# Sums over channels as products on halves and quarters of the TensorE array

### What is the reference?

```python
# D: latent norms over 256 and 128 channels
q  = (rms_norm(cq, qa_g) @ qb_w)
kv = (rms_norm(ckv, kva_g) @ kvb_w)
# B: within a chunk, scores[t, s] = sum over k of q_t k_s decay(t, s); the case s == t is "the tree's diagonal"
scores = jnp.einsum('bhtk,bhsk,bhtsk->bhts', qt, kt, decay)
o_intra = jnp.einsum('bhts,bhsv->bhtv', scores, vt)
# B: norm of each head's 64 channels
o = rms_norm(o, norm_g.reshape(B_HEADS, B_DV))
# C: norm of each group's 128 channels
y = rms_norm(y * zg, norm_g.reshape(C_GROUPS, e * C_HEADDIM))

def rms_norm(x, g, eps=NORM_EPS):
    xf = x.astype(jnp.float32)
    return xf * lax.rsqrt(jnp.mean(jnp.square(xf), axis=-1, keepdims=True) + eps) * g
```

### What does the change do?

Each sum used to fill the whole array. Now ones of 64 columns write only 64 partitions, and several sums are placed side by side:

- Latent norms: the sums for q (two products of 128 channels) go to partitions 0 to 63 of bank 2, the sum for kv to partitions 64 to 127 of the same bank; bank 3 is no longer used here.
- Tree's diagonal and squares of B (head_sums): four products of 64 rows by 64 columns, each on its own quarter of the array, into halves of two banks.
- Squares of C: two products of 64 columns into the two halves of bank 4; bank 5 is no longer used here.

Each sum now lies on 64 partitions only, so whoever reads it does so twice, once for each half of the output partitions: four instructions on 64 partitions where there were two on 128. The matmul instructions are 6 before and after for the latent norms, 4 before and 8 after for the diagonal and for B, 4 before and after for C.

```diff
@@ -999,11 +999,10 @@
                 def d_sums():
                     pe.wait_ge(*n("d_tok"))
                     take(2)
-                    for b in range(2):
-                        ins = mm(bank(2), c("ones"), SQD[:, b, :], start=(b == 0), stop=(b == 1))
-                    ins.then_inc(SEMS["ba2"], 1)
-                    take(3)
-                    mm(bank(3), c("ones"), SQD[:, 2, :], start=True, stop=True).then_inc(SEMS["ba3"], 1)
+                    half_ones = c("ones", 0, 64)
+                    mm(bank(2)[0:64], half_ones, SQD[:, 0, :], start=True, stop=False)
+                    mm(bank(2)[64:128], half_ones, SQD[:, 2, :], start=True, stop=True)
+                    mm(bank(2)[0:64], half_ones, SQD[:, 1, :], start=False, stop=True).then_inc(SEMS["ba2"], 1)
 
                 def d_query(h):
                     x = (6, 7, 2, 3)[h]
@@ -1064,11 +1063,19 @@
                             ins = nc.tensor.transpose(bank(2 + cc)[:, t * P:t * P + P], OD[:, t, cc * P:cc * P + P], c("ident"))
                         ins.then_inc(SEMS[f"bd{2 + cc}"], 1)
 
+                def head_sums(src, b0, who):
+
+                    low, high = slice(0, 64), slice(64, 128)
+                    take(b0)
+                    take(b0 + 1)
+                    for rows, cc, b, o in ((low, 0, b0, low), (high, 0, b0 + 1, high), (low, 1, b0, high), (high, 1, b0 + 1, low)):
+                        ins = mm(bank(b)[o], c("ones")[rows, 0:64], src[rows, cc, :], start=True, stop=True)
+                        if cc:
+                            ins.then_inc(SEMS[f"{who}{b}"], 1)
+
                 def b_diag():
                     pe.wait_ge(*n("b_mul"))
-                    for cc in range(2):
-                        take(6 + cc)
-                        mm(bank(6 + cc), c("pair64"), MB[:, cc, :], start=True, stop=True).then_inc(SEMS[f"bd{6 + cc}"], 1)
+                    head_sums(MB, 6, "bd")
 
                 def b_level(i):
                     pe.wait_ge(*n("b_mul"))
@@ -1139,9 +1146,7 @@
 
                 def b_sums():
                     pe.wait_ge(*n("b_tok"))
-                    for cc in range(2):
-                        take(4 + cc)
-                        mm(bank(4 + cc), c("pair64"), SQB[:, cc, :], start=True, stop=True).then_inc(SEMS[f"ba{4 + cc}"], 1)
+                    head_sums(SQB, 4, "ba")
 
                 def a_mean():
                     pe.wait_ge(*n("a_mul"))
@@ -1225,9 +1230,10 @@
 
                 def c_sums():
                     pe.wait_ge(*n("c_tok"))
+                    take(4)
                     for g in range(2):
-                        take(4 + g)
-                        mm(bank(4 + g), c("ones"), SQC[:, g, :], start=True, stop=True).then_inc(SEMS[f"ba{4 + g}"], 1)
+                        ins = mm(bank(4)[64 * g:64 * g + 64], c("ones", 0, 64), SQC[:, g, :], start=True, stop=True)
+                    ins.then_inc(SEMS["ba4"], 1)
 
                 def head(l, j, h, lo=0, hi=KD, first=False):
 
@@ -1923,9 +1929,10 @@
                         mark("d_tok")
                 mark("d_misc")
                 full(2)
-                released(af(RD[:, 0, :], bank(2), ACT.Ln, bias=epsc[:, 0:1], scale=1.0 / 256), 2)
-                full(3)
-                released(af(RD[:, 1, :], bank(3), ACT.Ln, bias=epsc[:, 0:1], scale=1.0 / P), 3)
+                for x, width in ((0, 256), (1, P)):
+                    for rows in (slice(0, 64), slice(64, 128)):
+                        ins = af(RD[rows, x, :], bank(2)[64 * x:64 * x + 64], ACT.Ln, bias=epsc[rows, 0:1], scale=1.0 / width)
+                released(ins, 2)
                 step(act.drain())
                 af(RD[:, :, :], RD[:, :, :], ACT.Exp, scale=-0.5).then_inc(SEMS["d_root"], 1)
                 evac(4, 6)
@@ -2062,9 +2069,13 @@
                 late(24, 1)
                 log_exp()
                 late(24, 2)
-                for cc in range(2):
-                    full(4 + cc)
-                    released(af(RB[:, cc, :], bank(4 + cc), ACT.Ln, bias=epsc[:, 0:1], scale=1.0 / 64), 4 + cc)
+                for x in range(2):
+                    rows = slice(64 * x, 64 * x + 64)
+                    full(4 + x)
+                    for cc in range(2):
+                        src = slice(64 * ((x + cc) % 2), 64 * ((x + cc) % 2) + 64)
+                        ins = af(RB[rows, cc, :], bank(4 + x)[src], ACT.Ln, bias=epsc[rows, 0:1], scale=1.0 / 64)
+                    released(ins, 4 + x)
                 late(24, 3)
                 step(act.drain())
                 af(RB[:, :, :], RB[:, :, :], ACT.Exp, scale=-0.5).then_inc(SEMS["b_act"], 1)
@@ -2076,9 +2087,11 @@
                 af(SQC[:, :, :], YC[:, :, :], ACT.Square).then_inc(SEMS["c_tok"], 1)
                 late(26, 3, 5, 4)
                 log_exp()
+                full(4)
                 for g in range(2):
-                    full(4 + g)
-                    released(af(RC[:, g, :], bank(4 + g), ACT.Ln, bias=epsc[:, 0:1], scale=1.0 / P), 4 + g)
+                    for rows in (slice(0, 64), slice(64, 128)):
+                        ins = af(RC[rows, g, :], bank(4)[64 * g:64 * g + 64], ACT.Ln, bias=epsc[rows, 0:1], scale=1.0 / P)
+                released(ins, 4)
                 step(act.drain())
                 af(RC[:, :, :], RC[:, :, :], ACT.Exp, scale=-0.5).then_inc(SEMS["c_act"], 1)
                 nc.scalar.preload_act_table_set("exp_and_others")
@@ -2900,9 +2913,13 @@
                 def b_diag():
                     dve.wait_ge(*n("b_tok"))
                     n("b_tok", 3)
-                    for cc in range(2):
-                        got(6 + cc)
-                        released(tt(TM[:, cc, :], bank(6 + cc), PJ2[:, 4 + cc, :], ALU.mult), 6 + cc)
+                    for x in range(2):
+                        rows = slice(64 * x, 64 * x + 64)
+                        got(6 + x)
+                        for cc in range(2):
+                            src = slice(64 * ((x + cc) % 2), 64 * ((x + cc) % 2) + 64)
+                            ins = tt(TM[rows, cc, :], bank(6 + x)[src], PJ2[rows, 4 + cc, :], ALU.mult)
+                        released(ins, 6 + x)
 
                 def b_pick(i):
                     m = 1 << i
```

### What does the profiler show before the change?

The page is one execution under the profiler, slowest core; times in us unless marked ns, Lnnn a source line. Parts: engine busy times, 40 slices in busy tenths (PEclk is TensorE's granted clock), DMA queues, the critical chain, the costliest instruction groups (busy, mean ns, idle before and its releaser), DMA issues.

```text
span 1493.3 us, 19079 instructions
## 1 busy us (share of the span) xinstructions
PE 1464.6 (98%) x7332; PEld 1106.9 (74%) x7332; DVE 983.3 (66%) x1698; ACT 458.3 (31%) x959; POOL 97.2 (7%) x70
## 2 busy tenths in 40 slices
PE   8999999999999999999999999999999999999997
PEld 6886777888888888888888844555878845556875
DVE  6849476633777666777634258878784477877864
ACT  3674544430121111111100142233543342144442
POOL 0252000000000000000000042000000160000000
PEclk9999999999999999999999999999999999999999
DMA  5211111142113222222223222112132312111132
GB/s 216 85 43 57 57 57 57 57 160 85 71 59 111 85 85 85 85 85 85 85 85 108 77 98 71 43 57 72 43 128 84 117 53 71 43 58 43 57 119 79
DMA packets 38298, 120.11 MB, mean 80 GB/s; under 512 B 4000, under 2 KB 8352, under 8 KB 37696
## 3 DMA queue, kind: packets, MB, share of 16 engines
q1 hardware_dynamic: 37872, 116.66, 22.5%
q0 software_dynamic: 336, 2.23, 0.4%
HBM read 112.58 MB, written 6.29 MB: 80 GB/s over the span
## 4 chain that ended last, share of the span: by engine, by line
PE 87%; DVE 9%; DVEq 1%; issue 1%; ACT 1%; DMA 0%; SPq 0%; ACTq 0%
PE PS L866 20%; PE PS L963 14%; PE PS L933 9%; PE PS L686 5%; PE PS L537 5%; PE PS L1241 4%; PE PS L810 4%; PE PS L1419 3%; PE PS L991 3%; PE PS L1395 3%; PE PS L526 2%; PE PS L642 2%; PE PS L1040 1%; PE PS L780 1%; PE PS L1012 1%
## 5 line engine op out<-in xcount | busy, mean ns | idle before, releaser
L963 PE MATMUL PS<-HN,ring 128*128 128x512 f32 x576 | 258.0, 595 | 0.0
L963 PEld LDWEIGHTS PS<-HN,ring 128*128 128x128 f32 x576 | 107.0, 190 | 121.1 <-issue 118.8
L866 PE MATMUL PS<-SC 128*128 128x257 f32 x624 | 144.1, 380 | 3.2 <-DVEq L2242 3.1
L1754 ACT ACTIVATE SC<-PS 128x257 f32<-128x257 f32 x60 | 23.1, 385 | 375.2 <-PE PS L866 297.0
L866 PEld LDWEIGHTS PS<-SC 128*128 128x128 f32 x624 | 118.2, 190 | 21.4 <-DVEq L2242 4.4
L2862 DVE SCALAR_TENSOR_TENSOR SC<-SC 128x512 f32<-128x512 f32 x120 | 109.7, 914 | 5.8 <-issue 0.5
L866 PE MATMUL PS<-HN,ring 128*128 128x257 f32 x352 | 79.8, 380 | 0.0
L866 PEld LDWEIGHTS PS<-HN,ring 128*128 128x128 f32 x352 | 66.8, 190 | 9.5
L537 PE MATMUL PS<-HN,ring 128*128 128x257 f32 (+1 forms) x320 | 71.6, 383 | 0.0
L537 PEld LDWEIGHTS PS<-HN,ring 128*128 128x128 f32 x320 | 60.4, 190 | 10.1 <-issue 1.0
L1241 PE MATMUL PS<-HN,ring 128*128 128x256 f32 x256 | 56.4, 380 | 0.0
(11 more groups left out here) (589 smaller groups left out, 2762.9 us busy)
## 6 DMA issues: line engine op xcount, KB each, us to landing
ring<-wst SPq DMA_DIRECT2D x188, 512.0 KB, 3.3
outT<-X SPq DMA_DIRECT2D x18, 256.0 KB, 4.3
X<-xT SPq DMA_DIRECT2D x16, 264.0 KB, 5.9
X<-outT SPq DMA_DIRECT2D x16, 256.0 KB, 5.2
V<-small POOLq DMA_DIRECT2D x2, 1024.0 KB, 7.1
outT<-X SPq DMA_DIRECT2D x4, 384.0 KB, 2.6
V<-s5w SPq DMA_DIRECT2D x1, 1280.0 KB, 10.6
consts<-cst SPq DMA_DIRECT2D x1, 1235.5 KB, 13.2
```

Source lines behind the costliest of these rows:

```text
L866: ins = mm(PS[at % 8 // 2][:, at % 2, 0:257], left[:, b * P:b * P + P], right[:, b, :], start=(b == 0), stop=(b == 3))
L963: ins = mm(bank(b), ring[:, r, i * P:i * P + P], HN[:, i, 0:SEQ], start=(i == 0), stop=(i == KD - 1))
```

### How long did it take before?

| what | value |
|---|---|
| median of 3 runs | 1494.95 us (1494.23 to 1495.15) |
| span of the profiled execution (page) | 1493.3 us |
| PE (TensorE matmul) busy | 1464.6 us, 98% |
| PEld (TensorE weight load) busy | 1106.9 us, 74% |
| DVE (VectorE) busy | 983.3 us, 66% |
| ACT (ScalarE) busy | 458.3 us, 31% |
| chain that ended last, by engine | PE 87%, DVE 9% |
| mean granted TensorE clock | 0.998 |

### What did the forecast say?

TensorE was taken to set the pace. Over two layers, -1.7 (latent norms) - 1.4 (B) + 0 (diagonal) + 2.4 (C) = -0.7 us, no change that counts: 1494.3 us, range 1491.0 to 1497.2.

### Did it help?

The kernel needs nearly the same time, 0.21% more.

| | before | after |
|---|---|---|
| median (18 runs each) | 1494.71 us | 1497.84 us |
| lowest to highest | 1494.15 to 1495.15 | 1496.54 to 1499.52 |
| span of the profiled execution | 1493.3 us | 1494.4 us |
| mean granted TensorE clock in it | 0.998 | 0.996 |

The ratio is 1.0021 (95% interval 1.0014 to 1.0028): the kernel became slower by 3.1 us, outside the range forecast. The profiled execution is the lowest of the 18 (1496.54 us), so its trace shows the smallest part of the loss; over all 18 the time varies by 3 us, where that of the kernel before varies by 1.

A forecast was written before the change was run, and what follows sets the result against it.

The forecast's parts named there:

- Latent norms and squares of B: TensorE goes on with weight products: gain 0.85 us per layer (norms), about 0.7 (B, if quarters overlap, four chances in five).
- Squares of C: ScalarE sets the end: product's gain lost in TensorE's wait, two more logarithms delay next stage 1.2 us per layer, +2.4.
- Tree's diagonal: TensorE's gain becomes waiting for ScalarE; VectorE's two extra multiplies, 1.3 us, almost exactly fit 1.28 us of slack; about 0.
- The strongest way to the other side: Quarters not overlapping, VectorE's extra work on the path, C's delay whole: -1.7 + 2 + 2.4, about 1498 us.

### Why was the prediction wrong?

No change was forecast (1494.3 us, at most 1497.2); measured were 1497.84 us against 1494.71. The largest cost, and the main cause of the loss, is that ScalarE reads the squares of C with four logarithms of 64 partitions in place of two of 128, in a stretch where ScalarE sets the end: with these two reads alone split, all products as before, the kernel took 1497.75 us against 1494.69. Most of that cost was foreseen. Not foreseen was that the gains which should have paid for it, 2.5 us, would go at the tree's diagonal and in a clock that fell: with C put back as it was, the changed kernel was no faster than the one before (1495.08 us against 1494.69).

- Latent norms and squares of B, forecast at -3.1 us in sum: right in mechanism. These two alone gave 1492.10 us against 1494.63, -2.5 us. Halves start in the same moment, and four quarters (eight instructions) take 1.09 us where two full products took 1.88 to 1.99. TensorE goes on with other products while the sums are read, so two more reads cost next to nothing. A half set saved 0.72 us where 0.85 was forecast, a set of quarters 0.80 us in the first layer where 0.7 was. That makes 3.0 us over two layers; some 0.5 of them did not reach the end, in small pieces that were not followed up.
- Squares of C, forecast at +2.4 us: right in mechanism, the size off. A 64-partition logarithm was taken at 0.61 us from copies; four took 2.78 us, 0.70 each, against 1.27 for two. So the path grows by 1.5 us per layer, 3.06 measured for the reads alone. The shorter products give nothing back: the changed squares of C alone took 1498.49 us. The Trainium skill, "ScalarE: Activation LUTs", section "What ACT_TABLE_LOAD costs", gives an ACTIVATE a fixed part plus a part by its free length, and none by partitions; the trace agrees, with 512 elements at about 0.7 us on 64 partitions as on 128.
- Tree's diagonal, forecast at 0: this step failed. TensorE's gain did become waiting, as said (1.03 to 1.70 us). But VectorE's four multiplies took 2.80 us, where two took 1.28, and the 1.5 us more are more than the 1.28 us of slack behind them; a later wait of TensorE for VectorE grew from 0.27 to 0.67 us, 0.4 us per layer. And behind the longer wait the granted clock can fall. With C as before and the diagonal changed, the kernel took 1495.08 us, with the diagonal as before too 1492.10: at the diagonal 3.0 us are lost, the whole gain of the other two places. The traces of these two kernels, each counted from its first product of the latent norms, place 2.1 of the 3.0: 0.4 in the first layer, the wait for VectorE, and 1.7 in the second, where the clock fell. Another 0.3 lie between the span and the time (last section). The execution traced is the lowest of its kernel, 0.5 us below the median; what the higher ones lost was not traced.
- The granted clock was missing from the forecast. TensorE is left with longer waits in two places, 1.70 us behind the diagonal (before 1.03 to 1.30) and 2.95 us behind C (before 0.92), and behind them the granted clock falls from 2.4 to 1.2 GHz for several microseconds, in some executions and not in others. Behind the diagonal of the second layer eight instructions took 5.09 us (with C as before) and 6.48 us (with the wait behind C filled) for 3.65, and little of that is taken up later. Behind C the profiled execution of the change hid it in a later wait of 1.55 us; with the squares of C alone changed it reached past that wait in the second layer, 4.90 us for 3.69. With products that nobody reads put in both waits, and nothing else changed, the clock stayed up, ten executions lay within 0.6 us, and the median was 1496.53 us: the falls cost 1.3 us in the median, and the spread of 3 us is theirs. Filling the place behind C alone did not help (1498.67 us, 1496.79 to 1501.03). The Trainium skill, "TensorE: Matmul & The Clock Gate", Part 1, says that the clock is gated by how busy the engine has been; the trace agrees, 1.00 and 0.50 being its two levels here and each fall following a longer wait.

At full clock the parts add up: -2.5 (latent norms and squares of B alone), +0.8 (the wait for VectorE, two layers), +3.1 (the reads of C alone, where the traced execution hid the low clock in a later wait) and +0.3 (between span and time) give +1.7 us, and with both waits filled +1.9 was measured (1496.53 against 1494.63). With the 1.3 us of the clock that makes 3.2, for the 3.1 measured. A run with the diagonal alone was not made.

The strongest way to the other side that the prediction named came to about 1498 us (its terms give 1497.7), close to what was measured, but by other terms: quarters that do not overlap (they do), VectorE's extra work at 2 us (0.8 at full clock) and C's delay at 2.4 (3.1), without the clock. That the numbers agree is luck.

### What carries over to other kernels?

A sum on half the partitions saves array time, but whoever needs it on all partitions reads it twice, and here a read of 64 partitions cost as much as one of 128 (about 0.7 us): do it where TensorE has other work and the reader has slack (here -2.5 us), not where the reader's chain ends the stage (+3.1 us). Before you shorten a product, look at the next wait of TensorE: a gain ahead of it only lengthens the wait (here from 1.03 to 1.70 us), and behind a longer wait the granted clock can fall, as it did here. Where the spread between runs of the changed kernel is wider than before, compare the granted clock of the runs.

### What was not expected of the hardware?

- The granted clock fell behind waits of only 1.7 us when eight short instructions on quarters of the array ran ahead of them, and did not fall in the profiled execution of the kernel before behind waits of 1.30 and 1.55 us. The wait decides it only in part: in both profiled executions in which the clock fell behind the diagonal of the second layer, it stayed up behind the same wait (1.72 and 1.73 us) in the first, and in the profiled execution of the change it stayed up there in both layers. How often it falls, or how long it stays down, differs from run to run of the same kernel (mean clock 0.994 to 0.996 over the 18 runs of the change). Whether the work on quarters itself counts for less was not tested apart from the wait.
- Products that nobody reads, placed in two waits, made the changed kernel 2.1 us faster than with one of them filled (1496.53 against 1498.67 us).
- A logarithm of 64 partitions follows the one before it after about 0.70 us, one of 128 after 0.58 us (1.27 us for two, of which the last takes 0.69). Why the halves follow each other more slowly stays open.
- Between a run's span and its time lie 1.7 to 1.9 us in the kernel before (1494.20 for a span of 1492.3) and in the kernels with the diagonal as before, and 2.1 to 2.2 us in the four kernels with the diagonal on quarters (1496.54 for 1494.4). What the 0.3 us are stays open.
